# An encoder layer with experts: the down weights loaded in four pieces of 32 partitions, so that VectorE writes the hidden values in their natural order

### Which function is being tuned?

```python
def grouped_moe(h, w_router, b_router, w_gate, w_up, w_down):
    ...
    for e in range(N_EXPERTS):          # 16 experts, D_MODEL 1024, D_EXPERT 512
        hidden = jax.nn.silu(hf @ w_gate[e]) * (hf @ w_up[e])
        y = y + gates[:, e:e + 1] * (hidden @ w_down[e])
    return y.reshape(b, t, d)
```

### What does the change do?

The down weights are loaded as four transfers. Transfer q takes rows 128 q to 128 q + 127 and writes partitions 32 q to 32 q + 31; partition 32 q + j gets the four rows 128 q + 32 b + j, 4 KB each. The product on VectorE is written and read without a stride. The wait of TensorE counts 64 instead of 16 for each expert, as four transfers add 16 each. Bytes, matmuls and the order of the loads stay.

```diff
                 k, e = 3 * (n % 3) + w, expert_of(n)
-                src = a[("w_exp_gate", "w_exp_up", "w_exp_down")[w]][0, e]
                 if w == 2:
-                    sp.dma_start(mw[k], src.rearrange("(p k) n -> p (k n)", p=P)).then_inc(w_ld[k], 16)
+                    src = a["w_exp_down"][0, e].rearrange("(q b j) n -> q j b n", q=4, j=UNIT)
+                    for q in range(4):
+                        sp.dma_start(mw_down[n % 3][UNIT * q:UNIT * q + UNIT], src[q]).then_inc(w_ld[k], 16)
                 else:
-                    sp.dma_start(mw[k].rearrange("p (k n) -> p k n", k=KD),
-                                 src.rearrange("(k p) n -> p k n", p=P)).then_inc(w_ld[k], 16)
+                    src = a[("w_exp_gate", "w_exp_up")[w]][0, e].rearrange("(k p) n -> p k n", p=P)
+                    sp.dma_start(mw[k].rearrange("p (k n) -> p k n", k=KD), src).then_inc(w_ld[k], 16)
...
-                v.tensor_tensor(hid.rearrange("p (k j) -> p j k", k=4), sil.rearrange("p (j k) -> p j k", k=4),
-                                bank(1)[:, 128:256].rearrange("p (j k) -> p j k", k=4), ALU.mult).then_inc(hid_done, 1)
+                v.tensor_tensor(hid, sil, bank(1)[:, 128:256], ALU.mult).then_inc(hid_done, 1)
...
-                    pe.wait_ge(w_ld[3 * (n % 3) + 2], 16 * (n // 3 + 1))
+                    pe.wait_ge(w_ld[3 * (n % 3) + 2], 64 * (n // 3 + 1))
```

### What did one profiled run look like?

One profiled execution on the slowest core, in us unless ns is written; L12 is line 12 of the kernel. 1 busy time (PEld: TensorE's weight loads), 2 busy tenths in 40 slices (PEclk: granted clock), 3 DMA queues, 4 the chain that ended last, 5 costly groups with the idle time before them and its releaser, 6 DMA issues.

```text
span 1112.7 us, 22586 instructions
## 1 busy us (share of the span) xinstructions
PE 986.6 (89%) x9034; PEld 641.5 (58%) x9039; DVE 399.5 (36%) x941; ACT 250.1 (22%) x502; POOL 215.6 (19%) x319
## 2 busy tenths in 40 slices
PE   5899999998988989999999999896389998988992
PEld 4444874445664666667767775343256666655661
DVE  4100656994957765500000000334622222222221
ACT  5011224015765525410000000212011111111110
POOL 1000110212000000003000002002134545453552
PEclk9899999999999999999999999998599999998997
DMA  9632828219000226694040003704889999999944
GB/s 354 250 119 63 320 58 314 91 66 285 31 1 1 77 85 220 230 300 114 1 144 8 0 1 127 292 39 174 298 292 376 381 377 382 381 380 382 381 109 133
DMA packets 99425, 212.35 MB, mean 191 GB/s; under 512 B 10430, under 2 KB 24942, under 8 KB 96979
## 3 DMA queue, kind: packets, MB, share of 16 engines
q1 hardware_dynamic: 84160, 181.77, 44.8%
q0 software_dynamic: 14880, 28.88, 9.7%
q10 hardware_dynamic: 306, 0.56, 0.2%
HBM read 195.21 MB, written 18.08 MB: 192 GB/s over the span
## 4 chain that ended last, share of the span: by engine, by line
PE 63%; SPq 13%; DMA 8%; DVE 8%; ACT 4%; issue 3%; POOL 0%; DVEq 0%; ACTq 0%; POOLq 0%
PE ps L2120 12%; PE ps L1773 10%; PE ps L2131 6%; SPq L684 6%; PE ps L2226 6%; SPq L682 6%; PE ps L2175 4%; PE ps L1801 3%; PE ps L1820 3%; PE ps L2237 3%; DMA mem<-in_w_exp_up 3%; PE ps L1716 2%; DMA mem<-in_w_in 2%; PE ps L1734 2%; DMA mem<-in_x_sample 1%
## 5 line engine op out<-in xcount | busy, mean ns | idle before, releaser
L2226 PE MATMUL ps<-mem 128*32 128x256 f32 x3072 | 181.1, 388 | 25.1 <-DMA mem<-in_w_exp_up 15.5
L2226 PEld LDWEIGHTS ps<-mem 128*32 128x32 f32 x3072 | 119.3, 112 | 80.3 <-issue 37.8
L2120 PE MATMUL ps<-mem 128*128 128x320 f32 x512 | 139.2, 432 | 1.3 <-DVEq L1431 1.3
L2120 PEld LDWEIGHTS ps<-mem 128*128 128x128 f32 x512 | 97.2, 190 | 41.8 <-issue 1.5
L1773 PE MATMUL ps<-mem 128*128 128x512 f32 (+1 forms) x320 | 113.3, 514 | 1.8 <-ACT mem L973 0.9
L2237 PE MATMUL ps<-mem 128*32 128x256 f32 x1536 | 92.9, 379 | 5.4 <-DVE mem L1647 2.7
L785 POOL TENSOR_TENSOR mem<-mem 128x320 f32<-128x320 f32 x16 | 13.8, 861 | 386.8 <-DVEq L1472 386.8
L1773 PEld LDWEIGHTS ps<-mem 128*128 128x128 f32 x320 | 54.1, 190 | 58.6 <-issue 58.6
L1469 DVE TENSOR_TENSOR mem<-mem,ps 128x320 f32<-128x320 f32 x32 | 15.7, 490 | 192.9 <-PE ps L2131 192.9
L830 POOL DMA_INDIRECT expert_rows<-mem x48 | 76.5, 1593 | 42.4 <-POOL mem L828 34.1
L2237 PEld LDWEIGHTS ps<-mem 128*32 128x32 f32 x1536 | 58.7, 110 | 31.5 <-issue 9.6
(11 more groups left out here) (303 smaller groups left out, 1201.6 us busy)
## 6 DMA issues: line engine op xcount, KB each, us to landing
mem<-in_w_exp_gate SPq DMA_DIRECT2D x16, 2048.0 KB, 21.6
mem<-in_w_exp_up SPq DMA_DIRECT2D x16, 2048.0 KB, 27.3
mem<-in_w_exp_down SPq DMA_DIRECT2D x16, 2048.0 KB, 24.3
mem<-in_w_ada SPq DMA_DIRECT2D x12, 2048.0 KB, 14.6
mem<-in_w_in SPq DMA_DIRECT2D x9, 2048.0 KB, 14.2
mem<-in_cache_b_k SPq DMA_DIRECT2D x8, 1024.0 KB, 5.6
mem<-in_cache_b_v SPq DMA_DIRECT2D x8, 1024.0 KB, 9.0
mem<-in_w_out SPq DMA_DIRECT2D x2, 2048.0 KB, 10.9
```

Of the source, the lines that this page charges most:

```text
L2120: last = mm(b[:, 0:320], w[:, k, P * (m % 4):P * (m % 4) + P], hT[:, k, 320 * h:320 * h + 320], start=(k == 0), stop=(k == KD - 1))
L2226: last = mm(z[UNIT * q:UNIT * q + UNIT], hxT[:, UNIT * k:UNIT * k + UNIT], w[:, :, 512 * k + P * q:512 * k + P * q + P], start=(k == 0), s ...
```

### How long did it take before?

| | |
|---|---|
| time, median of 3 | 1114.84 us (1114.54 to 1116.83) |
| profiled execution | 1114.84 us, span 1112.7 us |
| mean granted TensorE clock | 0.963 |
| PE busy | 986.6 us (89%) |
| VectorE busy | 399.5 us (36%) |
| moved by DMA | 212.35 MB, mean 191 GB/s |
| queue of SyncE's loads (q1) | 84160 packets, 181.77 MB |
| down loads | x16, 2048.0 KB each, median 24.3 us from issue to landing |

### What was predicted before the run?

The prediction took weight loads to bound the expert loop from about 850 us. Thirteen down loads at +4.3 us gave +56 us, less 7 us, so +49 us: 1164 us, range 1138 to 1182, slower 0.92.

### Did it help?

The kernel now needs 8.1% more time.

The changed kernel took 1206.04 us (1200.07 to 1214.89), the kernel before, run beside it, 1115.84 us. The ratio is 1.0813 with a 95% interval of 1.0739 to 1.0887: about 91 us slower (82 to 99).

The account below looks back on a forecast made before the run.

Parts of the forecast that it names:

- The loads set the pace: Expert loop from about 850 us: held by weight loads, DMA engines full at 381 GB/s, TensorE computing 42.38 of 50 us.
- 4 KB rows are harmless, narrow destinations are not: Down loads: 4 KB rows to 128 partitions ran at 406 GB/s; pieces to 32 should run like 64 partitions, 213 GB/s.
- the strongest way to an unchanged time: Down loads: pieces on different halves overlap fully at 381 GB/s, shorter product gives back 2.5 us: 1112 us; faster 0.04, same 0.04.
- 4.3 us for each load: Each down load in the loop: 2.1 MB takes 9.85 us at 213 GB/s, not 5.5 at 381; thirteen give +56 us.
- 7 us taken off: Expert loop: 7 us off the +56, for slowdown hidden at the start and drifting engines colliding less, leaving +49 us.
- drift as a help: DMA engines in the expert loop: those that drift apart collide less; part of the 7 us taken off.
- The shorter product gives nothing: Contiguous product on VectorE: TensorE waited only 2.5 us for this step, so no gain while loads set the pace.

### Why the prediction had the direction and the cause right and the size wrong

**The main cause.** The changed kernel takes 1206.04 us instead of 1115.84 because each 2 MB down load is written to 32 neighbouring partitions at a time. While it passes, all 16 DMA engines are busy (share 1.03) but move 218 GB/s where nothing else is under way, instead of the 381 GB/s of the loop before. With this cut alone, rows of 16 KB and the strided product kept, the kernel took 1213.07 us (ratio 1.0861). With the changed kernel's rows, issues and product, and only the destination widened to 128 partitions, it took 1115.1 us (ratio 0.9981, 0.9955 to 1.0006). A row of 16 KB took 621 ns in the load to all 128 partitions, 1158 ns to 32 neighbours, 1159 ns to 64 neighbours and 620 ns to every fourth partition.

**The loads set the pace: right.** The prediction held that loads, and not TensorE, limit the expert loop. Before, the chain of waits between 850 and 960 us lay almost wholly in SyncE's load queue, with the DMA engines full at 381 GB/s. After, it still does, and 83.3 of the 87.1 us of added span lie in twelve steps of that queue, each from one expert to the next. TensorE doesn't wait for the down load itself (0.4 us) but for the up load queued behind it (74.6 us between 800 and 1150 us, against 15.5 us between 800 and 1045 us before). A slow transfer shows at its neighbour in the queue.

**4 KB rows are harmless, narrow destinations are not: right.** The prediction read this from two loads elsewhere in the kernel, 4 KB rows to 128 partitions at 406 GB/s and to 64 at a time at 213 GB/s. The runs bear out both. Two transfers of 64 neighbours took 1216.29 us, like four of 32; four transfers of 32 partitions taken every fourth one took 1111.93 us. So neither the number of transfers nor that of partitions counts, but which ones are written together. Nor did pieces for different halves overlap fully, by which the prediction had reckoned the strongest way to an unchanged time: the two transfers of 64 partitions wrote one half each. The Trainium skill ("SBUF — State Buffer", Door 1: The DMA port swizzle) says that partitions 0 to 31 and 0 to 63 reach the same 8 of 16 ports, and partitions 64 to 127 the other 8. All three times agree with it: the two blocks are slow alike, and every fourth partition, which by that rule reaches all 16, is fast.

**4.3 us for each load: too small, and this is the step that failed.** The prediction priced a down load as its own 2.1 MB at 213 instead of 381 GB/s and reckoned nothing for the traffic that shares the DMA engines with it. The step from one expert to the next grew by 6.9 us (18.9 to 25.8), and with rows of 16 KB by 8.0. With only seven narrow loads the kernel was 43 us slower (45 and 48 by the medians), 6.2 each, whether in a row or with a wide one between. The traces from 850 to 1000 us show what was left out. The rows of gate and up, which some engines already move while others are still in the down load, went from 87 to 98 ns (+1.4 us for an expert), and the gathers and scatters of the units, which pass meanwhile, from 161 to 236 ns (+0.5 us). The down rows themselves gave +3.6 us, less than was priced. With rows of 16 KB they gave +4.3 us, just the price, and the other traffic +3.5. Later in the changed kernel engines also stand empty: the share of busy engines is 0.97 from 1000 to 1100 us instead of 1.06, by an estimate 0.09 / 1.06 of a step of 28.2 us, 2.4 us.

**7 us taken off: wrong.** The prediction took them off for a start with engines not yet full and for engines that collide less once they drift apart. The start hid less than was reckoned: SyncE came to the third expert of its loop at 839.47 us before and at 850.74 us after, 11.3 us late already. It was 1.8 us late at the first expert, and the two steps between grew by 9.5 us together, more than the 8.7 that two loads have in the sum. For drift as a help there is no sign in any run. The trace has a hole instead, from 1073 to 1077 us, in which one series of down rows lags, SyncE cannot issue, and the rate falls to 44 GB/s. The added span is 1.8 us before the first step, 83.3 in the twelve, and 2.0 behind the last. That thirteen times 6.9, 90 us, also meets the measured 91 is in part chance, as the thirteenth load has no step of its own.

**The shorter product gives nothing: not contradicted, and not shown.** VectorE's product lost its stride. It fell from 384 to 286 ns, 4.7 us over 48 units. The run that has it together with a wide destination is not clearly faster than before. That run also has rows of 4 KB, which take 5% more engine time, 0.25 us a load or some 3 us for thirteen by an estimate, so it cannot exclude a gain of that size.

**What stays open.** Against the mean step of before, the step grew by 6.0 us from 850 to 975 us and by 9.3 us after 1003 us. Drift that is carried from one narrow load to the next would make seven in a row dearer than seven apart; both cost 43 us, so that is not borne out, though intervals of some 18 us would hide a small part. Nor does the step rise through the loop with narrow rows of 16 KB: 28.1 us over the same five experts and 28.2 us over the last four. What lets an engine fall behind late in the loop of the changed kernel is not settled.

### What carries over to other kernels?

A load that is cut for the sake of a layout should be judged by which partitions each piece writes, not by its bytes or its number of pieces: here 32 or 64 neighbours at a time halved the rate, 32 with a step of four did not. Where loads set the pace, price such a piece by more than its own bytes: here 6 to 8 us for each load instead of 4.3, as what shares the DMA engines is slowed too. A layout wish is better met on the side that has slack, as the strided product did, whose extra 98 ns for each unit made no difference that could be told from zero.

### What was not expected of the hardware?

- Rows of 4 KB to 128 partitions took 163 ns, four of them 652 ns, against 621 ns for one of 16 KB: 5% more engine time, with no loss that shows in the time (ratio 0.9981).
- A full set of busy DMA engines says little of the rate: the same share of 1.06 stood beside 381, 300 and 267 GB/s in the stretch from 900 to 950 us of three kernels: before, changed, and with 16 KB rows to 32 neighbours.
- After standing still for a load, TensorE had a granted clock of 0.50, its lower level of 1.2 GHz, and the first 64 gate and up matmuls took 6.08 us (from 1072.98 us), later ones 3.64. That this costs little while the loads set the pace is argued from the chain of waits, not tested.
